# Every fourth weight block of the MLP chain issued whole instead of as two column halves

## The diff under test

A new helper looks at the index k of the block within its tile. Where k is 3 or 7 it issues one matmul over the whole block of 128 columns; elsewhere it issues the two halves as before. The two loops of the chain that run over weight blocks call it. The sums of squares, which use `mm_halves` too, stay as they are.

```diff
 RING = 17
+WHOLE = 4
...
                 mm(dst[0:H64], w[:, 0:H64], x, start=start, stop=stop)
                 return mm(dst[H64:P], w[:, H64:P], x, start=start, stop=stop)
+
+            def mm_ring(k, dst, w, x, start, stop):
+
+                if k % WHOLE == WHOLE - 1:
+                    return mm(dst, w, x, start=start, stop=stop)
+                return mm_halves(dst, w, x, start, stop)
...
                     for k in range(KC):
                         if ready:
                             ready(r, k)
-                        i = mm_halves(dst(r), wcol(u, k, r), rhs[:, k, :], start=k == 0, stop=k == KC - 1)
+                        i = mm_ring(k, dst(r), wcol(u, k, r), rhs[:, k, :], start=k == 0, stop=k == KC - 1)
...
                         for k in range(DOWN_K):
-                            i = mm_halves(ytile(t), ring[u % RING][:, k * P:(k + 1) * P], mid[:, part * DOWN_K + k, :],
+                            i = mm_ring(k, ytile(t), ring[u % RING][:, k * P:(k + 1) * P], mid[:, part * DOWN_K + k, :],
                                    start=part == 0 and k == 0, stop=part == 1 and k == DOWN_K - 1)
```

## What the kernel has to compute

```python
def conv_ffn(h, w_up, conv_w, w_down):
    a, v = jnp.split(h @ w_up, 2, axis=-1)
    return (jax.nn.silu(dwconv(a, conv_w)) * v) @ w_down

def short_conv_mixer(h, w_in, conv_w, w_out):
    gate_b, gate_c, xt = jnp.split(h @ w_in, 3, axis=-1)
    return (gate_b * dwconv(gate_c * xt, conv_w)) @ w_out

def reference(...):
    for layer in range(DEPTH):                      # DEPTH = 2, D_MODEL = 1024, D_FF = 2816, SEQ = 512
        ...
        y = hybrid_mixer(...) if even else short_conv_mixer(h, sc_w_in, sc_conv_w, sc_w_out)
        x = x + mod[2] * rms_norm(y, norm_mix_post[layer])
        h = modulate(rms_norm(x, norm_ffn_pre[layer]), mod[3], mod[4])
        x = x + mod[5] * rms_norm(conv_ffn(h, w_up, conv_w, w_down), norm_ffn_post[layer])
    return x
```

## Baseline

| | |
|---|---|
| time, median of 3 runs | 718.34 us (715.84 to 719.37) |
| the profiled execution, its own time and its span | 715.65 us, 712.9 us |
| spans of the cores | 699.0 to 713.2 us |
| mean granted TensorE clock of the cores | 0.884 to 0.899 |
| busy: PE, PEld, DVE, ACT, POOL | 77%, 69%, 43%, 33%, 21% of the span |
| moved from 400 us to the end | 87.08 MB, mean 278 GB/s |
| of it by the instruction queue q8 | 46 packets, 0.75 MB |
| DMA share and rate, 540 to 570 us | 1.00, 339 GB/s |
| DMA share and rate, 660 to 690 us | 0.71, 242 GB/s |

### Its profile

One profiled execution on the slowest core, in us unless ns is written; L12 is line 12 of the kernel. 1 busy time (PEld: TensorE's weight loads), 2 busy tenths in 40 slices (PEclk: granted clock), 3 DMA queues, 4 the chain that ended last, 5 costly groups with the idle time before them and its releaser, 6 DMA issues.

```text
span 712.9 us, 19878 instructions; the slowest of 8 cores (699.0 to 713.2 us)
## 1 busy us (share of the span) xinstructions
PE 548.9 (77%) x8980; PEld 490.8 (69%) x8980; DVE 303.5 (43%) x733; ACT 234.0 (33%) x496; POOL 146.7 (21%) x94
## 2 busy tenths in 40 slices
PE   1439969899965496898999967778776676687796
PEld 0117759898865375787888857778766675687786
DVE  0439445064489968975644462312200311222201
ACT  2315385885684661101112233211101210321112
POOL 1100034726643642135532200000000000000000
PEclk9968998699987786889999969889989899889999
DMA  8961736446618890043662599998999999788830
GB/s 241 337 203 45 198 127 207 119 177 196 233 60 311 250 314 30 1 136 125 215 237 85 194 321 335 331 352 312 294 322 341 342 341 323 286 266 278 279 131 19
DMA packets 30468, 158.87 MB, mean 223 GB/s; under 512 B 3760, under 2 KB 4528, under 8 KB 19504
## 3 DMA queue, kind: packets, MB, share of 16 engines
q1 hardware_dynamic: 30384, 157.61, 66.6%
HBM read 157.30 MB, written 0.29 MB: 221 GB/s over the span
## 4 chain that ended last, share of the span: by engine, by line
PE 55%; DVE 16%; issue 10%; DMA 8%; ACT 7%; SPq 3%; POOL 1%; DVEq 0%; POOLq 0%
PE ps L531 17%; PE ps L532 15%; DMA w_raw<-in_hyb 7%; DVE blocks_inv L1634 3%; DVE sub_prod L1631 3%; PE ps L561 3%; PE ps L820 2%; PE ps L675 2%; PE ps L843 2%; ACT blocks L1245 1%; PE ps L822 1%; PE ps L571 1%; PE ps L538 1%; PE ps L539 1%; PE ps L540 1%
## 5 line engine op out<-in xcount | busy, mean ns | idle before, releaser
L531 PE MATMUL ps<-h_win,ring 128*64 128x72 f32 x1792 | 133.0, 242 | 20.9 <-issue 14.9
L531 PEld LDWEIGHTS ps<-h_win,ring 128*64 128x64 f32 x1792 | 130.0, 152 | 23.6 <-issue 23.6
L532 PE MATMUL ps<-h_win,ring 128*64 128x72 f32 x1792 | 133.1, 242 | 16.4 <-issue 16.4
L532 PEld LDWEIGHTS ps<-h_win,ring 128*64 128x64 f32 x1792 | 129.9, 152 | 17.1 <-issue 17.1
L2003 POOL TENSOR_TENSOR mod_acc<-mod_acc,mod_blk 128x1024 f32<-128x1024 f32 x35 | 83.0, 2373 | 138.5 <-ACT mod_blk L1204 135.3
L532 PE MATMUL ps<-mid,ring 128*64 128x72 f32 x704 | 50.5, 234 | 11.8 <-issue 11.8
L532 PEld LDWEIGHTS ps<-mid,ring 128*64 128x64 f32 x704 | 48.8, 144 | 9.3 <-issue 9.3
L531 PEld LDWEIGHTS ps<-mid,ring 128*64 128x64 f32 x704 | 48.7, 144 | 7.3 <-issue 7.3
L531 PE MATMUL ps<-mid,ring 128*64 128x72 f32 x704 | 50.4, 234 | 3.8 <-issue 3.8
L1458 DVE SCALAR_TENSOR_TENSOR gate<-ps,vec,gate 128x71 f32<-128x71 f32 x88 | 21.6, 287 | 66.3 <-ACT gate L1368 65.5
L1204 ACT ACTIVATE mod_blk<-mod_blk,cvec 128x1024 f32<-128x1024 f32 x35 | 38.9, 1139 | 15.0 <-DMA mod_blk<-in_mod_w 15.0
(11 more groups left out here) (298 smaller groups left out, 1337.5 us busy)
## 6 DMA issues: line engine op xcount, KB each, us to landing
ring<-in_up SPq DMA_DIRECT2D x44, 1024.0 KB, 11.5
ring<-in_down SPq DMA_DIRECT2D x32, 704.0 KB, 6.0
mod_blk<-in_mod_w SPq DMA_DIRECT2D x40, 512.0 KB, 6.4
pe_blk<-in_mod_w SPq DMA_DIRECT2D x40, 512.0 KB, 6.1
ring<-in_sc_in SPq DMA_DIRECT2D x12, 1024.0 KB, 11.1
mod_raw_a<-in_mod_w SPq DMA_DIRECT2D x8, 1024.0 KB, 25.6
q_raw<-in_hyb SPq DMA_DIRECT2D x6, 1024.0 KB, 10.1
w_raw<-in_hyb SPq DMA_DIRECT2D x5, 1024.0 KB, 8.8
```

Of the source, the lines that this page charges most:

```text
L531: mm(dst[0:H64], w[:, 0:H64], x, start=start, stop=stop)
L532: return mm(dst[H64:P], w[:, H64:P], x, start=start, stop=stop)
```

## On the chip

The kernel now needs 30.0% more time.

The changed kernel took 933.14 us (median, 932.72 to 954.84) against 718.36 us before: a ratio of 1.300, 95% interval 1.296 to 1.305. It is 215 us slower. Some executions of any kernel run in a slower state, with a lower clock on one die, and times are compared without them: that leaves 932.72 to 933.37 us here, and 712.48 to 722.31 us for 8 of the 13 executions of the kernel before that were made beside the experiments.

What follows compares the result with a forecast made beforehand. The prediction took TensorE to bound the MLP chain, the last 290 us. Instruction waits saved, 34 to 38 us, against 29 us added work gave net 5 to 9 us; keeping 5 gave 713 us, range 702 to 727.

Steps and rivals of the forecast that it cites:

- 29 us more work for 320 whole blocks: MLP chain: making 320 of 1,376 blocks whole adds 0.09 us of TensorE work each, 29 us in all.
- instruction waits: TensorE idle inside MLP chain blocks, read as waiting for instructions: 58.6 us in 30 waits, 20 to 25 us to remain.
- The price of a whole block, 0.21 to 0.22 us: MLP chain block as one full-width product of two passes, priced from the scan's 0.22 us; as halves 0.125 us.
- the strongest way to a slower kernel: MLP chain: half/full width switches expose some 0.06 us each, work grows about 19 us more, half hidden: 724 us; slower 0.26.
- each fetch of instructions: MLP chain: five of 46 16 KB instruction packets go; each fetch covers some 1.2 us more work, hiding that much per wait.
- the 4.2 us between two waits: MLP chain: TensorE's work before each wait inside a block, 4.2 us in the kernel before.
- The caution that they would hold back a gain: MLP chain: weight transfers nearly saturated, so only 5 us of the net 5 to 9 us gain is kept.

## Looking back

### Why the prediction was wrong

The prediction was a gain of 5 us, to 713 us: 29 us more work for 320 whole blocks, against 34 to 38 us of instruction waits saved. Measured were 215 us more. The main cause is the single whole block between halves, which changes the matmul width twice in every four blocks. Each change costs TensorE a gap, and in this pattern TensorE's clock, which falls at the waits between the layers, did not come back: it stood at 1.2 GHz through both up projections and the mixer between them. With as many whole blocks gathered into whole units the kernel took 721.12 us, level with 720.66 us before; with the whole blocks in pairs, half the changes of width, 730.16 us instead of 933.14.

- **The price of a whole block, 0.21 to 0.22 us, was right for a stream of them and wrong for one between halves.** It was taken from a run of full-width products, and a kernel with every block whole, at full clock, showed the same 0.22 us. Between halves the slot of a whole block was 0.90 - 3 x 0.125 = 0.525 us, so the added work was 0.40 us a block and not 0.09: 128 us instead of 29 at full clock. The slot of 0.525 us is 0.31 us more than a whole block in a stream of them, two switches of about 0.155 us. The prediction named the switch as the strongest way to a slower kernel, but at 0.06 us a time.
- **What the switch is.** With four quarters of 32 columns in place of each whole block, the first pass started 0.17 us after the one before it and the first pass behind took 0.11 us, as round a whole block, and the kernel took 772.32 us. So the gap comes with the change of column width, to narrower as to wider, and not with the wide load. The Trainium skill, "TensorEngine Tiling (Array Packing)", Key Properties, says that changing the tiling mode, and not just the tile, drains TensorE. By that rule the trace agrees, with a price of about 0.155 us for each change here.
- **The clock had no term in the sum.** The granted clock went from about 0.89 to 0.72 on average. It fell at the waits between the layers, as it had before; but before, the dense halves brought it back in the same stage (0.92 on average in the first up projection), and with one whole block in four it stood at 0.50 through both up projections, 137 us each, and at 0.51 in the mixer between them. With TensorE kept busy by a few extra products during those waits, the changed kernel entered the up projections at full clock, held it at 1.00 and took 769.40 us. So the low clock cost the change 164 us, the larger step that the prediction missed. The kernel before also loses its clock at these waits and was not run with the extra products, so how much of the 164 us it shares is not shown.
- **The instruction waits went further than forecast, by longer work and not by fewer instructions.** 20 to 25 us of the 58.6 us were to remain; 0.7 us did, so 58 us were gained. The low clock is not needed for this: with TensorE kept busy, at full clock, 0.2 us were left. Nor are fewer instructions: with quarters, 2,560 instructions more than before, the waits fell as well, to 22.9 us. The prediction let each fetch of instructions cover 1.2 us more work; with 4 blocks taking 0.90 us instead of 0.50, and 28 instructions instead of 32, the 4.2 us between two waits become, as an estimate, 8.6 us, and the 4.4 us more are longer than the longest wait of 3.7 us. That the waits are for instructions was read from their places in the trace; no run shows it directly.
- **The sum of the three terms.** 128 us for the gaps and the longer blocks plus 164 us for the clock minus 58 us for the waits are 234 us; 215 were measured. Where the 19 us lie is not shown; the time that the kernel before loses to its own low clock at the waits between the layers is the likely place.
- **The weight transfers did not bind.** In the up projections, where most of the loss arose, the DMA share fell to 0.38 to 0.44. The caution that they would hold back a gain was beside the point.

What keeps the clock from coming back is shown only in part. Gaps are not needed: with every block whole and hardly a switch, the clock stood at half for 599 us and the kernel took 1,047.36 us; with the waits between the layers filled, the same kernel held full clock and took 783.81 us. Gaps are not enough: with four quarters in place of each whole block there are as many gaps of much the same size, and the clock came back (0.94 in the first up projection). The number of whole blocks does not decide either: with the same 320 in pairs the mean clock was 0.88 to 0.91. Of the patterns that were run, only single whole blocks between halves and an unbroken stream of whole blocks failed to win it back in the up projections. Which property of a stretch of matmuls decides is left open here.

### What to carry to other kernels

Keep one column width for a whole stretch of matmuls; where two have to be mixed, gather them, for a change of width costs about 0.155 us here, more than a whole block of weights costs as two halves, 0.125 us. Read the granted clock stage by stage before pricing a change of TensorE work, ask whether the new pattern can win the clock back after the next idle stretch, and price a block from rows in which its neighbours are those that it will have. Most of the instruction waits did go, but this paid nothing even where the blocks were gathered: 721.12 us against 720.66.

### What the runs showed of the hardware

- A stage can be 100% busy and stay at 1.2 GHz: PE was busy for 137 of 137 us at a granted clock of 0.50, and with every block whole the spell lasted 599 us. The same instructions entered at full clock held 1.00. In these kernels the clock depended on how the stage was entered.
- A full-width pass over 72 tokens takes 0.111 us in a stream at full clock, and a pass of two halves side by side 0.0625 us. The Trainium skill, "TensorE: Matmul & The Clock Gate", LDWEIGHTS (loading the stationary operand), gives a weight load as the number of columns divided by 1.2 in ns; worked out from that page as an estimate, 128 columns take 107 ns and 64 columns 53 ns. At full clock the trace agrees with the first, 0.111 us for a pass, and is consistent with a load of 64 columns that hides behind a pass of 0.0625 us. At half clock it does not: 236 passes in 50 us are 0.21 us for a pass with a load of 128 columns, twice the estimate, and there the measurement decides.
- Every change of column width cost about 0.155 us round a whole block of 128 columns and, by 0.78 - 0.50 = 0.28 us for two changes, 0.14 us round four quarters of 32.
